# Tile 0's choices and rows begin during the queries, and a quarter of the query weights and of both tables is multiplied unsplit

**Profiler page.** One profiled execution on the slowest core, in us unless ns is written; L12 is line 12 of the kernel. 1 busy time (PEld: TensorE's weight loads), 2 busy tenths in 40 slices (PEclk: granted clock), 3 DMA queues, 4 the chain that ended last, 5 costly groups with the idle time before them and its releaser, 6 DMA issues.

```text
span 3186.3 us, 38915 instructions
## 1 busy us (share of the span) xinstructions
PE 2834.2 (89%) x13536; PEld 2440.2 (77%) x13536; DVE 2239.5 (70%) x2997; ACT 850.1 (27%) x997; POOL 1980.8 (62%) x1093
## 2 busy tenths in 40 slices
PE   7999989999899999989999989988387988898885
PEld 6888778788688988988888888887365766676674
DVE  5006744510701899888989898988588988898889
ACT  1004400000111333333333333332133333343332
POOL 5666645466554478888888888888654434443531
PEclk9999999999999999999999999999699999999998
DMA  5222272142233899999999999998788998898896
GB/s 206 92 94 98 95 277 79 66 185 92 73 107 102 347 352 347 350 344 349 349 354 348 357 345 356 347 356 294 267 320 345 386 346 341 340 384 340 353 378 249
DMA packets 231951, 861.30 MB, mean 270 GB/s; under 512 B 56272, under 2 KB 135248, under 8 KB 138960
## 3 DMA queue, kind: packets, MB, share of 16 engines
q0 software_dynamic: 96256, 402.90, 34.9%
q1 hardware_dynamic: 88944, 400.58, 33.9%
q10 hardware_dynamic: 46688, 57.03, 5.0%
HBM read 809.97 MB, written 50.46 MB: 270 GB/s over the span
## 4 chain that ended last, share of the span: by engine, by line
PE 27%; DVE 24%; DVEq 19%; issue 12%; DMA 7%; POOL 6%; ACTq 2%; ACT 1%; POOLq 1%; SPq 0%
DVE lo L1056 6%; PE psum L1244 5%; PE psum L1246 4%; PE psum L1245 4%; PE psum L1264 3%; PE psum L1266 3%; PE psum L1265 3%; DVE rows L1067 3%; DVE vg L1067 3%; POOL gate_d L654 2%; DVEq L1011 2%; DVEq L1021 2%; DVEq L1028 2%; DMA work<-products,work 2%; DVEq L1005 2%
## 5 line engine op out<-in xcount | busy, mean ns | idle before, releaser
L539 ACT ACTIVATE hi<-ring 128x1024 fp32r<-128x1024 f32 x512 | 535.7, 1058 | 1131.1 <-PE psum L1440 747.5
L1438 PE MATMUL psum<-src_high,hi 128*128 128x384 f32 x2048 | 710.0, 347 | 111.1 <-DVE lo L1056 108.4
L1056 DVE TENSOR_TENSOR lo<-ring,hi 128x1024 fp32r<-128x1024 f32 x512 | 621.0, 1221 | 214.8 <-ACT hi L539 188.8
L1440 PE MATMUL psum<-src_high,lo 128*128 128x384 f32 x2048 | 689.6, 337 | 0.0
L1439 PE MATMUL psum<-src_low,hi 128*128 128x384 f32 x2048 | 689.0, 336 | 0.0
L654 POOL DMA_INDIRECT gate_d<-work x256 | 596.8, 2331 | 78.0 <-issue 77.4
L1465 PE MATMUL psum<-hi,ab_high 128*128 128x512 f32 x1024 | 416.8, 407 | 156.0 <-DVE lo L1056 113.5
L1438 PEld LDWEIGHTS psum<-src_high,hi 128*128 128x128 f32 x2048 | 386.8, 189 | 172.0 <-DVE lo L1056 156.1
L625 POOL TENSOR_SCALAR w_high<-ring 128x1024 fp32r<-128x1024 f32 x160 | 180.4, 1127 | 407.0 <-PE psum L1246 249.3
L627 POOL TENSOR_TENSOR w_low<-ring,w_high 128x1024 fp32r<-128x1024 f32 x160 | 400.2, 2501 | 23.6 <-issue 0.2
L1466 PE MATMUL psum<-lo,ab_high 128*128 128x512 f32 x1024 | 406.5, 397 | 0.0
(11 more groups left out here) (225 smaller groups left out, 3950.8 us busy)
## 6 DMA issues: line engine op xcount, KB each, us to landing
ring<-u_units SPq DMA_DIRECT2D x128, 1024.0 KB, 7.4
ring<-peer_v SPq DMA_DIRECT2D x128, 1024.0 KB, 7.3
ring<-w_units SPq DMA_DIRECT2D x79, 1024.0 KB, 4.7
products<-mid ACTq DMA_DIRECT2D x32, 768.0 KB, 11.2
gate_d<-big ACTq DMA_DIRECT2D x16, 1024.0 KB, 13.4
big<-gate_d SPq DMA_DIRECT2D x24, 512.0 KB, 7.1
big<-products SPq DMA_DIRECT2D x24, 512.0 KB, 9.4
vg<-x_tok ACTq DMA_DIRECT2D x4, 1024.0 KB, 8.2
```

The source lines that it names most:

```text
L539: act.activation(hi4[:, slot % 4, :], wslot[slot // 2][:, half * HALF:(half + 1) * HALF], ACT.Copy).then_inc(hi_done, 1)
L1056: dve.tensor_tensor(lo4[:, slot // 2, half, :], wslot[slot // 2][:, half * HALF:(half + 1) * HALF], hi4[:, slot % 4, :].bitcast(F32), ALU. ...
L1438: pe.matmul(dst, wh, src_high[:, kt, P:SEQ], start=(kt == 0), stop=False)
L1440: mm = pe.matmul(dst, wl, src_high[:, kt, P:SEQ], start=False, stop=(kt == KT - 1))
```

**Starting point.**

- median of 3 runs: 3186.87 us (3185.84 to 3187.15)
- profiled execution: its own time: 3188.19 us
- its span, first to last instruction: 3186.3 us
- granted TensorE clock, mean: 0.967 of full speed
- PE / DVE / ACT / POOL busy, share of the span: 89% / 70% / 27% / 62%
- 128x384 split matmuls (table u), three lines, 2048 each: 710.0 + 689.0 + 689.6 us
- idle of PE ahead of them: 111.1 us, 108.4 of it until DVE's low parts
- 128x512 split matmuls (table v), three lines, 1024 each: 416.8 + 406.5 + 405.2 us
- idle of PE ahead of them: 156.0 us, 113.5 of it until DVE's low parts
- one low part of 128x1024 on DVE: 1221 ns, 512 of them
- one high part of 128x1024 on ACT: 1058 ns, 512 of them
- DMA over the span: 861.30 MB, mean 270 GB/s

**Task.**

```python
def block(xb):                       # one tile of 128 tokens
    q = (xb @ w_pq).reshape(128, 8, 2, 128)
    s1 = einsum('thd,hnd->thn', q[:, :, 0], sub_keys[:, 0])
    s2 = einsum('thd,hnd->thn', q[:, :, 1], sub_keys[:, 1])
    v1, i1 = top_k(s1, 16)
    v2, i2 = top_k(s2, 16)
    cand = (v1[..., :, None] + v2[..., None, :]).reshape(128, 8, 256)
    vs, ci = top_k(cand, 16)
    expert = take(i1, ci // 16) * 128 + take(i2, ci % 16)
    gates = softmax(vs)
    u = peer_u[expert]
    act = gelu(einsum('thkd,td->thk', u, xb))
    return einsum('thk,thkd->td', gates * act, peer_v[expert])
```

**Patch.** The first 12 of 16 blocks of the contraction stay split; the last four (`FULL_K`) are held whole in `src_full` and multiplied with the raw weights in full precision. In table v it is the fourth of four blocks of experts. Slots 6 and 7 of each chunk thus have no conversion and no subtraction. The query weights are now split by ScalarE and VectorE in the buffers of the tables, and choices, rows, ScalarE's small work, the loads of keys and GpSimd's scatters are placed by functions of the half unit `x`, which counts from the first query unit (32 for the queries, 8 for each of 32 chunks, 8 more).

```diff
+SLOTS = Q_HALVES + 8 * CHUNKS + 8
+FIRST_ROWS = 2 * K * HEADS
+FULL_K = 12
+GROUPS = [(0, 0), (0, 1)]
+for _n in range(24):
+    if _n in (1, 5, 9, 12, 16, 19):
+        GROUPS.append((0, sum(t == 0 for t, _ in GROUPS)))
+    elif _n >= 22:
+        GROUPS.append((1, _n - 22))
+    else:
+        _q = sum(t >= 2 for t, _ in GROUPS)
+        GROUPS.append((2 + _q % 2, _q // 2))
+def rows_by(x):
+    if x < 10:
+        return 0
+    if x < Q_HALVES:
+        return min(2 * K, 3 * (x - 9) // 2)
+    return min(FIRST_ROWS, 2 * K + 8 * (x - Q_HALVES + 1) // 9)
+def pieces_by(x):
+    first = 0 if x < 7 else min(8, 4 * (x - 6))
+    second = 0 if x < 12 else min(8, (x - 12) // 2 + 1)
+    rest = 0 if x < Q_HALVES else min(8 * 24, 4 * (x - Q_HALVES + 1) // 5)
+    return first + second + rest
...
-        gslot = [ring[:, 0, :], ring[:, 1, :], rows[:, 1, :], work[:, 0:D]]
+        src_full = big[:, FULL_K * SEQ:KT * SEQ].rearrange("p (k t) -> p k t", t=SEQ)
+        gslot = [ring[:, 0, :], ring[:, 1, :], rows[:, 1, :], big[:, (KT + FULL_K) * SEQ:2 * KT * SEQ]]
...
@@ sync
+            for u in range(NW, KT + 4 * CHUNKS):
+                fetch_before(u)
+                sp.wait_ge(halves_done, H_STREAM + 2 * (u + 1 - NW))
+                sp.dma_start(wslot[u % NW], w_units[U_PQ + u] if u < KT else u_units[u - KT]
+                             ).then_inc(w_landed[u % NW], 16)
             for n in range(2):
                 sp.wait_ge(scattered[n], 16 * K * HEADS)
             sp.wait_ge(chosen_all, 1)
             sp.wait_ge(p_stored, 16 * 2)
             load_ab(0, 0)
...
@@ scalar
+            def stream_high(x):
+                if x < Q_HALVES or x % 8 < 6:
+                    high(x, x % 8, 16 * (U_PQ // NW + x // 8 + 1))
...
-                act.activation(ab_high[n][:, :], ab_raw[n][0], ACT.Copy).then_inc(ab_high_done, 1)
+                act.activation(ab_high[n][:, 0:768], ab_raw[n][0][:, 0:768], ACT.Copy).then_inc(ab_high_done, 1)
...
@@ gpsimd
-            with pool.Fori(1, U_PEER // NW) as r:
+            with pool.Fori(1, U_PQ // NW) as r:
                 for s in range(NW):
                     split_unit(r, s)
+            def scatter_slot(n):
+                q = n // K
+                return max(piece_slot(SECOND_GROUPS[q], 7) + 1, Q_HALVES + 10 + 25 * n // 28)
...
+                if r >= NG:
+                    stores = scatters_before(stores, row_slot(r - NG))
+                row(r)
...
@@ vector
+            for x in range(4, SLOTS):
+                stream_low(x)
...
+                first_rows(x)
+                choices(x)
...
             def v_slots(h, first=False, last=False, choosing=True):
                 for k in range(24 if last else 32):
-                    low(264 + 32 * h + k, k % 8)
+                    if k % 8 < 6:
+                        low(split_count((SLOTS - Q_HALVES) // 8 + 4 * h + k // 8, k % 8), k % 8)
...
@@ tensor
-            def queries(n, p, first):
+            def queries(n, m, first, between=None, ready=None):
...
+                        if kt >= FULL_K:
+                            mm = pe.matmul(bank(p), wslot[m][:, kt * P:(kt + 1) * P], src_full[:, kt - FULL_K, :],
+                                           start=False, stop=(kt == KT - 1))
+                            continue
...
             def chunk_products(c, b, between=None):
...
+                                if q == 3:
+                                    mm = pe.matmul(bank(4 * b + m)[:, 0:TDP],
+                                                   wslot[q][:, half * HALF + at:half * HALF + at + P],
+                                                   src_full[:, kt - FULL_K, P:SEQ], start=False, stop=(kt == KT - 1))
+                                    continue
...
             def chunk_outputs(c, n, first=False, last=False):
...
+                                if m == 3:
+                                    v = wslot[m][:, half * HALF + part * COLS:half * HALF + (part + 1) * COLS]
+                                    mm = pe.matmul(dst, ab_raw[n][0][:, at:at + P], v, start=False, stop=end)
+                                    continue
```

More of the change, by code:

```diff
@@ L45, with split_count, slot_with, piece_slot @@
 SOFT_U = 3 * HEADS + 2
+SLOTS = Q_HALVES + 8 * CHUNKS + 8
[10 more added lines that the diff above has]
+        GROUPS.append((2 + _q % 2, _q // 2))
+SECOND_GROUPS = [m for m, (t, _) in enumerate(GROUPS) if t >= 2]
+def split_count(c, e):
+    return Q_HALVES + 6 * c + min(e, 6)
+def rows_by(x):
[9 more added lines that the diff above has]
+    return first + second + rest
+def slot_with(count, n):
+    x = 0
+    while count(x) <= n:
+        x += 1
+    return x
+def piece_slot(m, piece):
+    return slot_with(pieces_by, 8 * m + piece)
+def row_slot(r):
+    return slot_with(rows_by, r)
+def place_of(r):
+    return r % 4
+def landed_by(r):
+    return 16 * sum(place_of(n) == place_of(r) for n in range(r + 1))
 def two_pi_parts():
@@ L245, in build @@
         g_landed = [sem(f"g_landed{n}") for n in range(NG)]
+        late_row = [sem(f"late_row{n}") for n in range(NG)]
+        rows_free = sem("rows_free")
         slot_seen_free = sem("slot_seen_free")
@@ L302, in load_v, with fetch_keys @@
                 sp.dma_start(wslot[s], peer_v_b[NW * c + s]).then_inc(w_landed[s], 16)
-            def fetch_keys(m, group):
-                sp.dma_start(s_cp[m % 2], keys_g[:, bass.ds(group, 1), :].rearrange("p a n -> p (a n)")
-                             ).then_inc(keys_landed[m % 2], 16)
+            def fetch_keys(m):
+                t, h = GROUPS[m]
+                for n in range(2):
+                    sp.wait_ge(key_stored[n], 16 * (h + 1))
+                if m >= 2:
+                    sp.wait_ge(keys_used, m - 1)
+                sp.dma_start(s_cp[m % 2], keys_g[:, t * HEADS + h, :]).then_inc(keys_landed[m % 2], 16)
             def load_ab(c, n):
@@ L310, in load_ab, with fetch_before @@
                 sp.dma_start(ab_raw[n][1], products_c[c][:, :, P:TDP]).then_inc(ab_landed[n], 16)
[L312 to L355, removed]
+            def fetch_before(u):
+                for m in range(len(GROUPS)):
+                    at = 6 if m == 0 else 8 if m == 1 else -(-(piece_slot(m - 2, 0) + 2) // 2) + 3
+                    if at == u:
+                        fetch_keys(m)
+            for u in range(NW, KT + 4 * CHUNKS):
[3 more added lines that the diff above has]
+                             ).then_inc(w_landed[u % NW], 16)
             for n in range(2):
@@ L360, in _ @@
             load_ab(0, 0)
-            load_v(0, 3)
+            for s in range(NW):
+                load_v(0, s)
             load_ab(1, 1)
@@ L493, in _, with high @@
             act.dma_start(sub_sb, sub_t).then_inc(sub_landed, 16)
+            def high(n, slot, landed):
+                if isinstance(n, int) and n < Q_HALVES + 10:
+                    act.wait_ge(halves_done, H_STREAM + max(n - 3, 0))
+                else:
+                    act.wait_ge(halves_done, H_STREAM + n - (7 if slot in (2, 3) else 3))
+                half = slot % 2
+                if half == 0:
+                    act.wait_ge(w_landed[slot // 2], landed)
+                used = HALF // 2 if half and isinstance(n, int) and n < Q_HALVES else HALF
+                act.activation(hi4[:, slot % 4, 0:used], wslot[slot // 2][:, half * HALF:half * HALF + used], ACT.Copy
+                               ).then_inc(hi_done, 1)
+            def stream_high(x):
+                if x < Q_HALVES or x % 8 < 6:
+                    high(x, x % 8, 16 * (U_PQ // NW + x // 8 + 1))
+            for x in range(4):
+                stream_high(x)
             act.wait_ge(var_ready, HEADS + 1)
@@ L517, in peer_s @@
                               key_st[p].rearrange("p (t n) -> p t n", t=TT)).then_inc(key_stored[p], 16)
[L519 to L540, removed]
             def softmax(m):
@@ L573, in u_slots, with small_work @@
+            def small_work(x):
+                for g in range(HEADS):
+                    ahead = 3 if g == 0 else 1
+                    if x == row_slot(2 * K * g + K - 1) + ahead:
                         act.wait_ge(dots_done, g + 1)
                         act.activation(act_g, act_u, ACT.Gelu_apprx_tanh).then_inc(gelu_out, 1)
-                    first = isinstance(g, int) and g == 0
-                    if k % 8 == 7 and (k < 31 or first):
-                        softmax((1 if first else 3 * g + 2) + k // 8)
@@ L578, in u_slots @@
[L578 to L586, removed]
+                for m in range(len(GROUPS)):
+                    if x == piece_slot(m, 4) + (4 if m == 0 else 2):
+                        softmax(m)
+            for n in range(KT):
+                stream_high(2 * n + 4)
+                if n:
+                    peer_s(n - 1, (n - 1) % 2)
+                small_work(2 * n + 4)
+                stream_high(2 * n + 5)
+                peer_q(n, n % 2)
+                small_work(2 * n + 5)
@@ L588, in ln2_sd @@
```

(183 more changed lines are left out.)

121 lines of the change are left out of this document (55 added, 66 removed).

**Outcome.** The kernel now needs 4.5% less time.

The kernel after the change takes 3042.44 us (median of 4 runs, 3038.12 to 3053.85) against 3187.01 us before (4 runs): a ratio of 0.9553, 95% interval 0.9536 to 0.957, so 145 us or 4.5% faster. The profiled execution took 3053.85 us with a span of 3052.1 us, the slowest of the four; the two traces differ by 134.2 us, so some 10 us of the gain are not in them.

The account below looks back on a forecast made before the run. It took TensorE as nearly full and, in u, released late by VectorE. Queries +11 and +8, u -32, between -40, v -32: together -85, 3102 us; with 3 for lost order on VectorE 3105, range 3050 to 3165.

Parts of the forecast that it names:

- VectorE releases TensorE late in u, and two subtractions fewer per chunk shorten it: While table u streams: VectorE's subtractions, rows and choice pieces delay TensorE; dropping two of eight subtractions takes 38.3 to 37.3 us a chunk.
- That 32 half units lasted 153 us: Table u before the change: 32 half units last 153.2 us, 38.3 a chunk, because VectorE releases TensorE late.
- The work of a chunk of u: TensorE in table u before the change: a chunk of 192 matmuls at 183 ns each has 35.1 us of work.
- the term of -32 us for u: Table u: 36.9 us of matmuls a chunk plus 0.4 of waits, 37.3 against 38.3, gives -32 us.
- Unsplit matmuls of 0.65 and 0.87 us: TensorE, one full precision matmul replacing three split: 0.65 us for 384 columns (three split 0.55), 0.87 for 512 (0.72).
- Between u and v: forecast -40: Stretch between tables u and v: scatters spread to end ahead of v's start save 40 us.
- The 45 us that this slice was said to have less than its neighbours: Slice 2230:2310 between u and v, before the change: 31.62 us of matmuls, some 45 us less than its neighbours carry.
- v: forecast -32: Table v: 24.3 us of matmuls a chunk, with waits and a lower clock 25.8 against 26.8, gives -32 us.
- The forecast fall of the clock: Table v: TensorE's clock falls below its 0.95 as the engine fills, part of the 25.8 us a chunk.
- Queries: forecast +19: Queries: 16 units of four matmuls, each 0.17 us more, +11 us, and +8 for waits on the first choice's keys.
- The way to slower: In u and v: DMA queues cause the waits, idle time stays, TensorE's added work is paid: 3254 us; slower has chance 0.06.

**Why the prediction was wrong in its main step, and right in others.**

The main cause of the measured gain is that GpSimd has less to do while table u streams, and ends its scatters before table v needs them. Before the change GpSimd's gathers and scatters set the pace of u: in 750 us of it GpSimd was busy 654.59 us with 314 instructions and spent 0.3 us of issue ahead of each, and it waited for nobody. With the last quarter of both tables unsplit and all else as before, u took 1240.6 us; with the scatters left out of that kernel it fell to 1131.9 us, close to TensorE's own work of 1126.

The change takes 32 of these 512 instructions, all gathers, out of this stage, into the queries, where GpSimd no longer splits weights and VectorE had been busy for 46.5 of 204 us. It also begins the scatters 33 us earlier and puts them in a new order, and the last one ends at 2127.8 us and not at 2280.3. u takes 1175.5 us, 65 us less than with only the quarter unsplit. How the 65 us divide is open, for no run parts the moved gathers from the new order: 32 instructions of 2.43 us would be 78 us, but the others became shorter as well (326 in 750 us, 2.30 us each, against 309 and 2.43, issue included), and TensorE, now busy 97% of the time, lets only a part of this show.

Open too is what makes GpSimd's instructions so long. The shortest gather in u took 0.98 us and the shortest scatter 1.59, the means are 1.87 and 2.34. Half the bytes in each gathered row did not shorten them; without scatters the gathers took 1.13. Whether GpSimd is held by its own work on the scatters or by their 128 packets of 4 bytes each in the queue behind it, no run shows.

By the traces the forecast missed by 27 us in u and by 14 in the queries; the other stages came out within 3 us of it. Point by point:

- "VectorE releases TensorE late in u, and two subtractions fewer per chunk shorten it": this step failed. With only the quarter unsplit, VectorE's busy time in the 750 us went from 669 to 621 us and u did not get shorter (1240.6 against 1234.9 us). TensorE did wait for VectorE's low parts, 108 us in all, but VectorE stood in a fixed order behind rows that GpSimd brought late. The time it was relieved of went into waiting: VectorE's groups of row instructions show 64 us of idle time until rows landed before the change and 135 us with the quarter unsplit and nothing else changed (both 1030:2200), and with the scatters left out as well 25 us (1030:2150). In that last run TensorE waited for low parts 4.5 us in all of u, with VectorE busier (679 us in the 750) than before. That 32 half units lasted 153 us was put down to VectorE's order; 32 gathers and 32 scatters of 2.39 us with their issue are 153 us as well, and the prediction has no sum for GpSimd.
- The work of a chunk of u was put at 35.1 us and is 33.3 us. The busy time of a window, divided by its count, has the slow first matmul after each wait in it; the starts are 0.173 us apart, not 0.183. So the room in u was 5 us a chunk, not 3.2, and the term of -32 us for u measured -59 in the traces. That it had the right sign was luck: it was to come from VectorE's two subtractions fewer, and these alone gave no gain (+6 us).
- Unsplit matmuls of 0.65 and 0.87 us: measured 0.64 and 0.86. That term was right.
- Between u and v: forecast -40, measured -40.4, by the cause given (scatters and choices end earlier). The kernel with only the quarter unsplit kept 42 us there; with tile 0's rows and choices back behind the queries but the scatters still paced, it was 1.8 us. The 45 us that this slice was said to have less than its neighbours are 39 to 42 by the same windows (31.6 us busy in 80, at the rates of 183 in 200 and 92.4 in 105).
- v: forecast -32, measured -34.9, of which -23 come with the unsplit quarter alone; no run explains the other 12. Putting the conversions back cost 16 us in v. The forecast fall of the clock did not come: the mean granted clock of 2500:2900 rose from 0.94 to 0.97, and the kernel with half the bytes gathered, in which TensorE was busy 398 of 400 us, held 1.00. These are the window of the kernel before, then the one of the kernel after:

```profile
2500.00:2900.00 400.00, 345.45 (x1439) 273.01 (x1437) 341.30 (x372) 138.04 (x140) 166.28 (x120) 0.94 0.92 352
```

```profile
2500.00:2900.00 400.00, 375.36 (x1379) 263.87 (x1379) 313.65 (x331) 109.91 (x115) 136.00 (x127) 0.97 0.95 370
```

- Queries: forecast +19 for unsplit matmuls and for waits on the first choice's keys, measured +4.7. TensorE is busy 197.6 us of 204 there, 192.2 before; the waits did not show.
- The way to slower (the queues are the limit, the idle time stays) was wrong for u and half right for v. In u a busy share of 0.98 was no limit: without scatters the queues moved 384 GB/s where they had moved 350. In v the bytes do hold TensorE: with half the bytes gathered v went from 829.3 to 768 us, and with each unsplit matmul of the kernel after replaced by three cheaper ones it did not move. In the kernel after, this shows as ScalarE waiting for the unit of table v (who waited for whom from 2210 to 3020 us: us in total, times, longest):

```profile
ACT hi L545 <- PE psum L1552: 222.7, 79, 13.7
ACT hi L545 <- DMA ring<-peer_v: 211.5, 55, 11.3
```

The trace of the kernel before had the sum: in 200 us of u GpSimd was busy 174.63 us with 84 instructions, and the missing 25.4 us are 84 times 0.3 us of issue. It would have shown that GpSimd never waited, and that a relief of VectorE alone had to be doubted.

The Trainium skill, on the page Perfetto Trace Analysis, section DMA Instruction — SWDGE (GPSIMD), says that the span of such an instruction ends when GpSimd has finished generating descriptors, and not when the data has moved. The trace agrees: with half the bytes in each gathered row GpSimd's instructions took 2.08 us each (314 in the 750 us), with whole rows 2.12 us (309). So the length of GpSimd's instructions is counted as time of that engine, and fewer bytes did not shorten it.

**What to carry to other kernels.**

Add an engine's busy time and its issue gaps over a stage before calling it free: an engine whose every gap reads "issue" never waits and can be the limit, at 87% busy too. When the work of one engine fits the period of a stage, add up the others in the same way, for a second one may fit as well. Take the cost of a pipelined matmul from the distance of starts, not from busy time over count, when the stage has waits in it.

**What the runs showed of the hardware that was not expected.**

- One scatter of 128 values of 4 bytes keeps GpSimd for 2.3 us (1.59 to 3.7) and 0.3 us of issue, no shorter than a gather of 1 MB (1.6 to 2.3 us by group, 0.98 the shortest). The gathers are shorter where no scatters stand between them: in the same 750 us five of six groups took 0.94 to 1.15 us without scatters, the sixth 1.66.
- A mean busy share of 0.98 of the DMA engines is not their limit. The same stage moved 350 GB/s at 0.98, and 384 GB/s at 0.99 once the scatters were gone.
- TensorE's granted clock was not lower in stretches where it was fuller. In v, over 2500:2900 of three kernels, it was 0.94 at 86% busy, 0.97 at 94% and 1.00 at 99.5%.
- Single precision matmuls of 384 and 512 columns, unsplit, came every 0.64 and 0.86 us against 0.52 and 0.68 for three fp32r ones of the same size (starts 0.173 and 0.227 us apart).
